# Rebuilding the attention of 64 sample rows over their cached memory: pairs of rows in four 32-column tiles

## What was changed

- The 8 requests are taken in the order 0, 4, 1, 5, 2, 6, 3, 7 as four pairs. The masked query and probability tiles have 32 columns in place of 64, and the two heads and two requests of a step go to four 32-column tiles of the array. The count of sample matmuls stays the same.
- Keys are turned in halves (8 transposes) into three rotating pairs of PSUM banks; the first request is turned inside the prompt loop, when u is 32. Turned keys have four places in place of two.
- Two more key places (in the split weights' room) and four more value places (in the turned keys' room); the keys of four requests are asked for ahead of the prompt loop.
- Chunks of the first two output products are put between the stages: half of chunk 0 of the second product ahead of the last scores, the other half behind them, halves of chunk 1 around the value products, and the next chunk behind the turning of the result.
- The masked queries are built after the prompt loop, the probability tile is cleared in two parts, the softmax's division moves from the probabilities to the result, and the copies are shared by ScalarE and VectorE.

```diff
     kt_hi = at("kt_hi", [P, KT, N_MEM], Q[1] + 32768, F32R)
     kt_lo = at("kt_lo", [P, KT, N_MEM], Q[1] + 40960, F32R)
-    kt_s = at("kt_s", [P, 2, KT, N_MEM], Q[1] + 32768)
+    kt_s = at("kt_s", [P, 4, KT, N_MEM], Q[1] + 32768)
+    k_spare = [at(f"k_spare{i}", [P, MT * D_MODEL], o_w + 8192 * (i + 1)) for i in range(2)]
+    v_late = [at(f"v_late{i}", [P, MT * D_MODEL], Q[1] + 32768 + 8192 * i) for i in range(4)]
     v_hi = at("v_hi", [P, MT, D_MODEL], Q[1] + 49152, F32R)
     v_lo = at("v_lo", [P, MT, D_MODEL], Q[1] + 57344, F32R)
-    ptm = at("ptm", [P, DEC_B, 2 * HEADS * N_SAMPLE], Q[1] + 49152)
+    ptm = [at(f"ptm{i}", [P, 1056], o_t + i * TILE) for i in range(2)]
     p_s = at("p_s", [P, D_MODEL // 2], Q[1] + 65536)
     pt_hi = [at(f"pt_hi{i}", [P, MT, 512], (o_t + TILE, Q[1])[i], F32R) for i in range(2)]
     pt_lo = [at(f"pt_lo{i}", [P, MT, 512], (o_t + 2 * TILE, Q[1] + 4096)[i], F32R) for i in range(2)]
-    qm = [at(f"qm{i}", [P, KT * N_SAMPLE], o_t + TILE + (i // 2) * TILE + (i % 2) * 2048) for i in range(4)]
+    qm = [at(f"qm{i}", [P, 1056], o_t + TILE + i * TILE) for i in range(2)]
     probs = at("probs", [P, 4, N_MEM], o_t)
...
 
-    def sample_half(h):
-
-        return slice(N_SAMPLE * (h % 2), N_SAMPLE * (h % 2) + N_SAMPLE)
-
-    def sample_turned(pair, part):
-
-        return PS[:, 3, :].rearrange("p (a h m t) -> p a m h t", a=2, h=2, m=2)[:, pair, part, :, :]
+    def sample_rows(h, g):
+
+        r0 = N_SAMPLE * (h % 2) + 32 * g
+        return slice(r0, r0 + 32)
+
+    def sample_turned(bank, part):
+
+        return PS[:, bank, 0:2 * P].rearrange("p (h m t) -> p m h t", h=2, m=2)[:, part, :, :]
+
+    def both_turned():
+
+        return PS[:, 6:8, 0:2 * P].rearrange("p a (j t) -> p a j t", t=N_SAMPLE)
+
+    def sample_columns(mv):
+
+        return mv[:, :, SEQ:T].rearrange("p (a j) t -> p a j t", a=2)
+
+    def key_place(s):
+
+        if s < 2:
+            return k_spare[s][:, :], g_in[s], (MAPS, 32)[s] + 16 * 17
+        r, k = {2: (2, 1), 3: (3, 1), 4: (1, 2), 5: (0, 2), 6: (2, 2), 7: (3, 2)}[s]
+        return kvring[:, r, :], bulk_in[r], 16 * k
+
+    def value_place(s):
+
+        r = {0: 1, 1: 0, 2: 2, 5: 3}.get(s)
+        if r is not None:
+            return kvring[:, r, :], bulk_in[r], 16 * 3
+        i = {3: 0, 4: 1, 6: 2, 7: 3}[s]
+        return v_late[i][:, :], br_in[i], 16 * 5 + 16 * 5
+
+    def turned_columns(pair, g):
+
+        return PS[:, 2 + 3 * pair, 0:2 * P].rearrange("p (j g c l) -> p g c j l", j=4, g=2, c=C_ROWS)[:, g, :, :, :]
+
+    def turn_banks(s, half):
+
+        b = 2 * ((2 * s + half) % 3)
+        return PS[:, b:b + 2, :]
+
+    def placed(tile, first, blocks):
+
+        x = blocks * 32 + DEC_L
+        rows = tile[:, first:first + C_ROWS * x].rearrange("p (c x) -> p c x", c=C_ROWS)
+        return rows[:, :, 0:blocks * 32].rearrange("p c (j t) -> p c j t", t=32)[:, :, :, 0:DEC_L]
 
...
+        def kv_load(place, src):
+            dst, sem, _ = place
+            sp.dma_start(dst.rearrange("p (m d) -> p m d", m=MT),
+                         src.rearrange("(m p) d -> p m d", p=P)).then_inc(sem, 16)
+
+        def key_load(s):
+            kv_load(key_place(s), a["cache_mem_k"][0, S_ORDER[s]].rearrange("m h d -> m (h d)"))
+
+        def value_load(s):
+            kv_load(value_place(s), a["cache_mem_v"][0, S_ORDER[s]].rearrange("m h d -> m (h d)"))
...
-        for n in range(4):
-
-            if n < 3:
-                sp.wait_ge(moving_used, n + 1)
-            else:
-                sp.wait_ge(ready[(N_Q + 7) % 2], (N_Q + 7) // 2 + 1)
-            kv_load(n)
+        for n in range(2):
+            sp.wait_ge(moving_used, n + 1)
+            kv_load((kvring[:, n, :], bulk_in[n], 16), kv_dram[n])
+        sp.wait_ge(ready[(N_Q + 7) % 2], (N_Q + 7) // 2 + 1)
+        for s in range(4):
+            key_load(s)
         square(S_XO, w_sq["w_xo"], 0, 2)
-        for n in (5, 4, *range(6, 18)):
-            if n == 4:
-                sp.wait_ge(pv_ready, 16)
-            elif n == 5:
-                sp.wait_ge(at_vl, 1)
-            elif n < 14:
-                sp.wait_ge(ks_t, n - 5)
-            else:
-                sp.wait_ge(so_ready, n - 13)
-            kv_load(n)
+        sp.wait_ge(at_vl, 1)
+        key_load(4)
+        sp.wait_ge(pv_ready, 16)
+        key_load(5)
+        for s, turned in ((6, 2), (7, 3)):
+            sp.wait_ge(ks_t, 2 * turned + 2)
+            key_load(s)
+        for s, turned in ((0, 4), (1, 5), (2, 6)):
+            sp.wait_ge(ks_t, 2 * turned + 2)
+            value_load(s)
+        sp.wait_ge(ss_ready, 3)
+        value_load(3)
+        value_load(4)
+        sp.wait_ge(ks_t, 16)
+        value_load(5)
+        sp.wait_ge(ss_ready, 4)
+        value_load(6)
+        value_load(7)
         square(S_XO, w_sq["w_xo"], 2, 8)
...
         pool.wait_ge(pv_ready, 14)
-        for r in range(4):
-            ins = nc.gpsimd.memset(qm[r][:, :], 0.0)
-        ins.then_inc(qm_zero, 1)
-        pool.wait_ge(pv_ready, 16)
-        nc.gpsimd.memset(ptm[:, :, :], 0.0).then_inc(ptm_zero, 1)
-        with pool.Fori(0, (S_FF - S_XO) // 2) as i:
+        for g in range(2):
+            nc.gpsimd.memset(qm[g][:, 0:1024], 0.0).then_inc(qm_zero, 1)
+        pool.wait_ge(pt_ready, 32)
+        nc.gpsimd.memset(ptm[0][:, 0:1024], 0.0).then_inc(ptm_zero, 1)
+        pool.wait_ge(ks_t, 4)
+        split(S_XO)
+        split(S_XO + 1)
+        pool.wait_ge(ss_ready, 4)
+        nc.gpsimd.memset(ptm[1][:, 0:1024], 0.0).then_inc(ptm_zero, 1)
+        with pool.Fori(0, (S_FF - S_XO) // 2 - 1) as i:
             for j in range(2):
-                split(S_XO + j, i)
+                split(S_XO + 2 + j, i)
 
         def weight_lo(u, p):
...
                               start=(kt == 0 and e == 0), stop=(kt == KT - 1 and e == 2))
-                    if c == 0 and kt == 0 and e == 0:
+                    if c == begun and kt == 0 and e == 0:
                         mm.then_inc(w_begun, 1)
...
                     mm = mmul(PS[:, 6 + dt, :], v_[:, mt, d0:d0 + P], p_[G % 2][:, mt, :],
                               start=(mt == 0 and e == 0), stop=(mt == 1 and e == 2))
             mm.then_inc(pv_ready, 1)
+
+        def turn_keys(s, half):
+
+            g = 2 * s + half
+            src, sem, count = key_place(s)
+            if half == 0:
+                pe.wait_ge(sem, count)
+            if g < 3:
+                pe.wait_ge(*((e_ready, 32) if g < 2 else (pt_lo_done, 32)))
+            elif half == 0:
+                pe.wait_ge(ks_d, s - 1)
+            else:
+                pe.wait_ge(ks_a, s)
+            banks = turn_banks(s, half)
+            for k in range(C_ROWS):
+                kt = C_ROWS * half + k
+                for mt in range(MT):
+                    mm = tr(banks[:, k // 2, (2 * (k % 2) + mt) * P:(2 * (k % 2) + mt + 1) * P],
+                            src[:, mt * D_MODEL + kt * P:mt * D_MODEL + (kt + 1) * P], ident[:, :])
+            mm.then_inc(ks_t, 1)
 
...
                 attend(*ATTEND[u])
-
-
-
...
-        def sample_scores(b):
-            pe.wait_ge(ks_a, b + 1)
-            pe.wait_ge(ks_d, b + 1)
-            pe.wait_ge(qm_ready, b + 1)
+            if u == 32:
+                turn_keys(0, 0)
+                turn_keys(0, 1)
+
+        def sample_scores(i):
+
+            pe.wait_ge(ks_a, 2 * i + 2)
+            pe.wait_ge(ks_d, 2 * i + 2)
+            if i == 0:
+                pe.wait_ge(qm_ready, 2)
+                pe.wait_ge(o_lo, 16)
             for pair in range(2):
                 for dt in range(2):
                     for h in (2 * pair, 2 * pair + 1):
-                        d = 2 * h + dt
-                        mm = mmul(PS[sample_half(h), 4 + pair, 0:N_MEM], qm[b % 4][:, d * N_SAMPLE:(d + 1) * N_SAMPLE],
-                                  kt_s[:, b % 2, d, :], start=(b == 0 and dt == 0), stop=(b == 7 and dt == 1))
+                        for g in range(2):
+                            d = 2 * h + dt
+                            q0 = i * 256 + d * 32
+                            mm = mmul(PS[sample_rows(h, g), 6 + pair, 0:N_MEM], qm[g][:, q0:q0 + 32],
+                                      kt_s[:, (2 * i + g) % 4, d, :],
+                                      start=(i == 0 and dt == 0), stop=(i == C_ROWS - 1 and dt == 1))
             mm.then_inc(ss_ready, 1)
 
-        pe.wait_ge(e_ready, 32)
-        for b in range(DEC_B):
-            n = 2 + b
-            pe.wait_ge(bulk_in[n % 4], 16 * (n // 4 + 1))
-            if b >= 1:
-                pe.wait_ge(ks_a, b)
-                pe.wait_ge(ks_d, b)
-            for kt in range(KT):
-                for mt in range(MT):
-                    mm = tr(PS[:, kt // 2, (2 * (kt % 2) + mt) * P:(2 * (kt % 2) + mt + 1) * P],
-                            kvring[:, n % 4, mt * D_MODEL + kt * P:mt * D_MODEL + (kt + 1) * P], ident[:, :])
-            mm.then_inc(ks_t, 1)
-            if b == 1:
-                pe.wait_ge(o_lo, 16)
```

(198 more changed lines are left out.)

## What the kernel has to compute

```python
def cross_attend(h, k, v, w_q, w_o):
    Bn, L, _ = h.shape
    q = (h @ w_q).reshape(Bn, L, N_XHEADS, XHEAD_DIM)
    s = jnp.einsum('blhd,bmhd->bhlm', q, k).astype(jnp.float32) * (XHEAD_DIM ** -0.5)
    p = jax.nn.softmax(s, axis=-1).astype(v.dtype)
    o = jnp.einsum('bhlm,bmhd->blhd', p, v).reshape(Bn, L, D_MODEL)
    return o @ w_o
...
        x = x + m
        x = x + cross_attend(rmsnorm(x, P['norm_x_g'][l]), mem_k[l], mem_v[l], P['w_xq'][l], P['w_xo'][l])
        x = x + sq_relu_mlp(rmsnorm(x, P['norm_ffn_g'][l]), P['w_ff1'][l], P['w_ff2'][l])
```

## Where the time went without the edit

| | before |
|---|---|
| time, median of 3 (lowest to highest) | 2173.06 us (2171.75 to 2173.3) |
| span of the profiled execution | 2173.2 us |
| TensorE, matmul busy | 2107.9 us (97%) |
| VectorE / GpSimd / ScalarE busy | 1398.8 / 807.6 / 680.2 us |
| chain that ended last | PE 85%, DVE 10%, ACT 2%, issue 1%, DMA 1% |
| HBM read, written | 196.40 MB, 76.49 MB |

### Its profile

How to read it: one execution, slowest core, us unless ns; L and a number is a source line. 1 busy time by engine, 2 the same in 40 slices (tenths; PEclk the granted TensorE clock), 3 DMA queues, 4 the chain that set the end, 5 groups by cost and what they waited for, 6 DMA issues and landing times.

```text
span 2173.2 us, 35698 instructions
## 1 busy us (share of the span) xinstructions
PE 2107.9 (97%) x14648; PEld 2054.9 (95%) x14648; DVE 1398.8 (64%) x1645; ACT 680.2 (31%) x1087; POOL 807.6 (37%) x580
## 2 busy tenths in 40 slices
PE   6999999999999999999999998998999999999997
PEld 5999899999999999999999976898999999999997
DVE  5558899689434343467655263469888887864774
ACT  5332222034333333001111182124333334333334
POOL 3014100013444444444454312354544444544552
PEclk8999999999999999999999999999999999999999
DMA  7522342212333325455511215322434437655242
GB/s 238 151 83 88 119 132 80 63 50 92 120 101 100 119 83 212 133 196 159 172 39 45 80 51 196 134 84 86 164 119 161 137 131 269 209 158 162 102 154 83
DMA packets 230384, 274.63 MB, mean 126 GB/s; under 512 B 9688, under 2 KB 182744, under 8 KB 228167
## 3 DMA queue, kind: packets, MB, share of 16 engines
q1 hardware_dynamic: 214134, 248.79, 35.4%
q10 hardware_dynamic: 15841, 23.66, 3.0%
q0 software_dynamic: 256, 0.01, 0.0%
HBM read 196.40 MB, written 76.49 MB: 126 GB/s over the span
## 4 chain that ended last, share of the span: by engine, by line
PE 85%; DVE 10%; ACT 2%; issue 1%; DMA 1%; POOL 0%; ACTq 0%; DVEq 0%; SPq 0%; POOLq 0%
PE PS L1272 34%; PE PS L1551 15%; PE PS L1801 15%; PE PS L1746 14%; DVE slots_d L2580 1%; PE PS L1624 1%; DVE opnd L3184 1%; DVE w_lo L2603 1%; PE PS L1341 1%; PE PS L1303 1%; PE PS L1667 1%; PE PS L1654 1%; PE PS L1693 1%; PE PS L1609 0%; DVE g_opnd L2816 0%
## 5 line engine op out<-in xcount | busy, mean ns | idle before, releaser
L1746 PE MATMUL PS<-opnd,slot 128*128 128x272 f32 x2688 | 341.0, 289 | 5.0 <-DVE opnd L3184 1.8
L1746 PEld LDWEIGHTS PS<-opnd,slot 128*128 128x128 f32 x2688 | 339.5, 188 | 6.2 <-issue 3.1
L1801 PE MATMUL PS<-opnd,slot 128*128 128x272 f32 x2640 | 332.9, 288 | 0.0
L1801 PEld LDWEIGHTS PS<-opnd,slot 128*128 128x128 f32 x2640 | 331.8, 188 | 0.0
L1122 POOL TENSOR_TENSOR slot<-raw_A,slot 128x512 fp32r<-128x512 f32 x160 | 244.0, 1530 | 229.7 <-ACT slot L1831 229.2
L1087 POOL TENSOR_TENSOR w_hi<-w_raw,ones 128x512 fp32r<-128x512 f32 x86 | 111.0, 1291 | 319.7 <-PE PS L1272 215.5
L1551 PE MATMUL PS<-g_opnd,g_slot 128*128 128x272 f32 x1536 | 197.8, 289 | 3.6 <-DVE g_opnd L2816 3.4
L1551 PEld LDWEIGHTS PS<-g_opnd,g_slot 128*128 128x128 f32 x1536 | 195.6, 189 | 4.2 <-issue 4.2
L1272 PE MATMUL PS<-h_hi,w_hi 128*128 128x364 f32 x744 | 167.2, 333 | 2.4 <-DVE w_lo L2603 2.1
L1272 PE MATMUL PS<-h_hi,w_lo 128*128 128x364 f32 x744 | 164.0, 329 | 0.0
L1272 PE MATMUL PS<-h_lo,w_hi 128*128 128x364 f32 x744 | 163.9, 329 | 0.0
(11 more groups left out here) (380 smaller groups left out, 3931.0 us busy)
## 6 DMA issues: line engine op xcount, KB each, us to landing
hid_scratch<-stage SPq DMA_DIRECT2D x16, 1904.0 KB, 6.6
opnd<-hid_scratch SPq DMA_DIRECT2D x56, 544.0 KB, 6.0
tmp<-hid_scratch SPq DMA_DIRECT2D x32, 544.0 KB, 3.8
w_raw<-in_w_in SPq DMA_DIRECT2D x32, 512.0 KB, 4.1
g_raw_A<-in_w_in SPq DMA_DIRECT2D x64, 256.0 KB, 4.7
raw_A<-in_w_ff SPq DMA_DIRECT2D x64, 256.0 KB, 3.1
raw_A<-in_w_ff SPq DMA_DIRECT2D x32, 512.0 KB, 4.9
branch_scratch<-oring ACTq DMA_DIRECT2D x16, 544.0 KB, 2.7
```

The costliest lines, as they stand in the source:

```text
L1746: mm = mmul(product_of(u, p)[:, c, :], w, x[:, HC * c:HC * c + HC], start=(j == 0 and e == 0), stop=(j == PAIRS - 1 and e == 2))
L1801: mm = mmul(product2_of(t)[:, c, :], w, x[:, part, HC * c:HC * c + HC], start=(j == 0 and e == 0), stop=(j == 2 * PAIRS - 1 and e == 2))
```

## Forecast, written ahead of the run

TensorE was taken to bound the kernel (97% busy), working in order. Sample products 17 us, plus waits 9, minus 1 for transfers, made 25 us off: 2148 us, range 2141 to 2160.

## Timing with the edit

Change in run time: -1.3%.

The changed kernel takes 2146.32 us (median of 4, 2145.4 to 2147.53) against 2173.18 us (median of 4, 2171.75 to 2173.88) for the kernel before: 26.86 us less, a ratio of 0.9873 with a 95% interval of 0.9862 to 0.9885. The forecast was 2148 us.

What follows compares the result with a forecast made beforehand.

Steps and rivals of the forecast that it cites:

- The pitch: Sample products: on four 32-column tiles about 60 ns a record, scores 15.4 to 7.7 us, values 17.3 to 7.7, saving 17.
- the values' term: Value products: 17.3 us falls to 7.7, part of it the clock, granted at a mean of 0.84.
- The waits: TensorE idle from 1306.2 to 1379.5: nearly all of 9.1 us removed, counted as 9 us.
- The transfers: After the loop: 11 MB at some 300 GB/s take about 37 us; one or two us may stay, counted as -1.
- Slower: Sample products: narrow tiles do not overlap, about 213 ns a record, 55 us for 33, near 2186 us; slower 0.03.
- milder: Sample products: weight loads hold the pitch at 117 ns, only the waits gain, some 2162 us; no separate chance given.

## Afterwards

### Why the prediction was right

The main cause of the measured 26.86 us is that four 32-column tiles of TensorE work side by side where two 64-column tiles did; it is the largest part, about half. With two of the four tiles left empty (the two requests of a pair are summed into the same rows), and everything else as in the changed kernel, the time was 2159.37 us: 13.05 us of the gain gone, and the pitch of the score records back at 112.5 ns from 58. The rest comes from the added places for values (2155.97 us without them, 9.65 us) and from the chunks of output products between the stages (2153.53 us with them back, 7.2 us). With all three undone the kernel took 2171.11 us, 24.8 us over the change; singly the three cost 29.9 us, since chunks and places partly cover the same wait for values (3.3 us with the chunks back, 7.55 without the places, 5.9 with all three undone).

- **The pitch.** The prediction read a pitch of 117 ns beside a record length of 385 ns as two records running at once, and put four tiles at 60 ns. Measured: 58 ns in the scores and 55 in the values (7.04 us for 128). Scores went from 15.4 to 7.7 us as forecast; values from 17.3 to 7.1 us where 7.7 was said, so the term came to 17.9 us and not 17. The prediction also said that TensorE takes its work in order. Among these records it does not (see the last section), and as all four tiles were at work in any order tried, the time did not depend on it.
- **What of it is tiles and what is clock.** The prediction had put part of the values' term down to the clock without a size. Value products on two tiles take 13.96 us at a granted clock of 1.00 with no wait among them; before they took 17.3 us busy at 0.84. So about 3 of the 10.2 us are the clock and 7 the tiles. The width of the tiles adds nothing to this: where the kernel before had a granted clock of 1.00 among its values, 32 records started in 3.45 us, 108 ns each, and with two of four narrow tiles empty the distance is 109 ns. The lower clock followed waits: before, TensorE was idle for 2.5 us between scores and values and then for 2.1 us among the values; with values in four places the clock of that stretch was 0.80 with 7.55 us idle in it. These figures are means over parts at 1.2 GHz (0.50) and at 2.4 GHz (1.00). In the kernel before, ahead of the second wait and behind it (stretch, length, busy time of PE, PEld, DVE, ACT and POOL, clock, DMA share, GB/s):

```profile
1357.00:1360.00 3.00, 3.00 (x30) 1.76 (x26) 0.00 (x0) 0.00 (x0) 0.00 (x0) 1.00 0.99 296
1362.30:1366.00 3.70, 3.70 (x22) 2.06 (x23) 0.00 (x0) 0.00 (x0) 0.00 (x0) 0.58 1.01 409
```

- **The waits.** From the end of the prompt loop to the end of the sample's attention there were 9.1 us of idle time before, of which the prediction took 8 off, keeping 1 for late values. All of it went: from the end of the loop to the end of the second output product TensorE is busy for all of 56.74 us, where it was busy for 76.87 of 86.02. With the chunks back 6.7 us of waits return, 3.3 of them for values.
- **The transfers.** The prediction had 11 MB at some 300 GB/s take just what TensorE needs, so that 1 or 2 us of waiting might stay, and took 1 off. This term came out at 0 us. The rate had been read where the ring of four places itself held transfers back; with the added places it rose to 345 GB/s during the scores and 415 in the 8.6 us ahead of the values. It is a near thing all the same: the last values, asked for at 1332.5 us of the span, landed 13.1 us later, 0.2 us before the first record of the step that multiplies them (1345.81 us). With the chunks back, when the values are wanted some 3 us earlier, TensorE waits 3.3 us for them.
- **The other side.** Slower, at about 2186 us, needed narrow tiles that do not overlap; milder, at 2162 us, needed weight loads that hold the pitch at 117 ns. Two tiles left empty rule out the first: the same narrow records take 112.5 ns each on two tiles and 58 on four. (The 213 ns that the prediction gave for one record on its tile stands in no row of the kernel before; measured, it is 2 x 109 = 218 ns in the values.) The second is ruled out by the pitch itself. A weight load of 32 columns is 110 ns long where one of 64 was 137, and loads overlap each other as the products do (128 of them busy for 3.75 us in the scores).
- **What stays open.** About 2 to 3 us lie in the parts that no run took apart: the first keys turned inside the prompt loop, the queries built after it, the later division and the shared copies. The kernel before waited 1.7 us at the end of the loop behind the clearing and building of queries, a wait that none of the kernels after has; that this is the greater part of the rest is argued, not shown. The scores, the values and the waits as measured add up to 27.0 us, close to the 26.86 of the medians; the two profiled executions differ by 29.5 us, so some 2 us of the difference between the traces belong to no term of the sum.

### What to carry to other kernels

When a record lasts longer than the distance to the next by more than a neighbouring kind of record does, it may already be sharing the array. The distance plus the excess is then an estimate of how long it holds its tile: here 117 + (385 - 275) = 227 ns, against 225 measured (twice the 112.5 ns of two tiles). The pitch forecast from such a reading, 60 ns, was within a few per cent of the 58 measured. To test such an overlap, leave tiles empty; changing the order of the records tested nothing here. And undo several parts together as well as singly: the single prices here add up to 29.9 us and the three parts together cost 24.8, since two of them cover the same wait for values.

### What the hardware showed that was not expected

Records for different column tiles do not wait for each other in program order. With four records in a row for the same tile the stage took no longer (2146.94 us against 2146.32, 32 score records still in 1.90 us), and the trace shows records of the second request starting between those of the first that the program issues ahead of them. All four tiles were at work: what set the pace was how many tiles were in use, not their order. The Trainium skill's page "TensorE: Matmul & The Clock Gate" says under "The mechanism" that matmuls start and end strictly in program order; the starts in this trace differ, and the measurement decides for this kind of record (fp32, 128 rows by 32 columns). The Trainium skill's page "TensorEngine Tiling (Array Packing)" states under "Key Properties" that tiles operate independently, each loading weights and multiplying beside the others; the trace agrees, with 1.86 us for 32 records on four tiles and 3.60 us on two.

The same section of the Trainium skill says that a change of the tiling mode drains TensorE. No run here shows a drain by itself, and such a change costs little: a step of 32 scores between full-width turnings comes to 58 ns a record, the four value steps without a change between them to 55 ns, so that at most about 0.1 us a step can be put down to it (on two tiles 112.5 and 109 ns, again 0.1 us).
